# Per-channel parameters and sample states laid out by the host, and a new order of the first transfers

**Profiler page.** The page is one execution under the profiler, slowest core; times in us unless marked ns, Lnnn a source line. Parts: engine busy times, 40 slices in busy tenths (PEclk is TensorE's granted clock), DMA queues, the critical chain, the costliest instruction groups (busy, mean ns, idle before and its releaser), DMA issues.

```text
span 2417.1 us, 39323 instructions; the slowest of 8 cores (2405.0 to 2417.1 us)
## 1 busy us (share of the span) xinstructions
PE 1925.1 (80%) x12526; PEld 958.3 (40%) x12734; DVE 1189.7 (49%) x1823; ACT 996.0 (41%) x1486; POOL 500.3 (21%) x731
## 2 busy tenths in 40 slices
PE   0445677569978998998899899989988998598744
PEld 0212233344444444444444444444444444344422
DVE  1778877545355434545553554445444535522121
ACT  2665665442534345353424434452534244232120
POOL 3546654420011000101110111012011101301210
PEclk9757888759999999999999999999999999898766
DMA  6556785394624652563365247425634652565536
GB/s 142 173 157 189 213 290 171 97 131 157 181 73 145 188 148 70 188 187 87 126 201 170 62 145 232 125 84 180 208 92 118 198 149 62 175 198 171 170 111 215
DMA packets 173296, 373.18 MB, mean 154 GB/s; under 512 B 29382, under 2 KB 35398, under 8 KB 173098
## 3 DMA queue, kind: packets, MB, share of 16 engines
q1 hardware_dynamic: 142666, 282.96, 38.9%
q0 software_dynamic: 30432, 87.71, 12.7%
HBM read 324.79 MB, written 57.32 MB: 158 GB/s over the span
## 4 chain that ended last, share of the span: by engine, by line
PE 63%; DVE 14%; ACT 8%; issue 8%; DMA 3%; SPq 2%; POOL 1%; DVEq 0%; ACTq 0%; POOLq 0%
PE psum L825 25%; PE psum L852 12%; PE psum L654 8%; PE psum L766 4%; PE psum L646 4%; ACT mem_g L1237 3%; DVE mem_w L1360 3%; PE psum L729 3%; DVE mem_w L1390 2%; PE psum L704 2%; DVE mem_g L1559 2%; DVE mem_g L1444 1%; PE psum L907 1%; PE psum L725 1%; DMA mem_r<-wu_s 1%
## 5 line engine op out<-in xcount | busy, mean ns | idle before, releaser
L825 PE MATMUL psum<-mem_g,mem_r 128*128 128x512 bf16 (+1 forms) x3104 | 627.4, 356 | 25.1 <-DMA mem_r<-wu_s 10.8
L825 PEld LDWEIGHTS psum<-mem_g,mem_r 128*128 128x128 bf16 x3168 | 286.8, 99 | 349.8 <-issue 24.6
L1237 ACT ACTIVATE mem_g<-psum 128x1024 bf16<-128x1024 f32 x224 | 229.2, 1023 | 353.6 <-PE psum L704 211.8
L852 PE MATMUL psum<-mem_r,mem_g 128*128 128x512 bf16 (+1 forms) x1365 | 350.1, 396 | 20.5 <-DVE xnT L1301 9.3
L1531 DVE TENSOR_TENSOR mem_g<-mem_q,psum 128x512 bf16<-128x512 f32 (+1 forms) x198 | 123.9, 629 | 429.0 <-PE psum L825 341.8
L1196 ACT ACTIVATE mem_q<-psum 128x512 f32<-128x512 f32 (+1 forms) x198 | 108.3, 551 | 356.9 <-PE psum L825 333.1
L654 PE MATMUL psum<-xnT,mem_r 128*128 128x512 bf16 (+1 forms) x995 | 205.6, 355 | 13.3 <-DVE mem_q L1314 10.8
L852 PEld LDWEIGHTS psum<-mem_r,mem_g 128*128 128x128 bf16 (+1 forms) x1452 | 138.1, 101 | 160.0 <-issue 43.5
L729 PE MATMUL psum<-mem_g,mem_kv 128*128 128x128 bf16 x1280 | 107.7, 232 | 70.6 <-DVE mem_g L1559 48.6
L1559 DVE TENSOR_TENSOR mem_g<-mem_g,mxa 128x1024 bf16<-128x1024 bf16 x128 | 98.8, 777 | 119.2 <-ACT mem_g L1237 119.1
L654 PE MATMUL psum<-xnT,mem_g 128*128 128x512 bf16 x500 | 130.7, 422 | 24.2 <-DVE xnT L1301 9.8
(11 more groups left out here) (193 smaller groups left out, 2704.9 us busy)
## 6 DMA issues: line engine op xcount, KB each, us to landing
mem_r<-wg_s SPq DMA_DIRECT2D x198, 256.0 KB, 4.0
mem_r<-wu_s SPq DMA_DIRECT2D x198, 256.0 KB, 3.9
mem_r<-wd_s SPq DMA_DIRECT2D x198, 256.0 KB, 2.7
mem_r<-wi_s SPq DMA_DIRECT2D x160, 256.0 KB, 3.4
mem_o<-xs SPq DMA_DIRECT2D x40, 512.0 KB, 5.6
mem_g<-xs SPq DMA_DIRECT2D x32, 512.0 KB, 5.3
o_y<-mem_g SPq DMA_DIRECT2D x32, 512.0 KB, 3.3
mem_x<-xs SPq DMA_DIRECT2D x24, 512.0 KB, 4.2
```

The lines of the kernel that those rows point to most:

```text
L825: m = pe.matmul(bank(b0 + (w == "u"))[:, 0:NT], lhsT=ring[:, slot_of(n, k), kc, :], rhs=xn2T[:, kc, 0:NT], start=(kc == 0), stop=(kc == 7))
L852: m = pe.matmul(bank(Q(n) + blk)[0:bs, :], lhsT=hmid[:, f, blk * bs:(blk + 1) * bs], rhs=wd[:, (f % 2) * 512:(f % 2 + 1) * 512], start=(f ...
L1237: act.activation(out=E[g % 3], in_=bank(P(n), 2), func=AF.Exp, scale=0.125).then_inc(*act_att.on(m, "exp", g))
```

**Starting point.**

- time, median of 3 runs: 2414.19 us (2413.78 to 2415.79)
- time of the profiled execution: 2418.6 us
- its span, slowest core: 2417.1 us (cores: 2405.0 to 2417.1)
- PE busy: 1925.1 us (80%)
- VectorE (DVE) busy: 1189.7 us (49%)
- ScalarE (ACT) busy: 996.0 us (41%)
- GpSimd (POOL) busy: 500.3 us (21%)

**Computes.**

```python
xn = rmsnorm(xp, norm_mix[l])
u, gate, q, k, v = project_in(xn, w_in[l])          # 1024 -> 5 x 512
...
def lru_group(u, gate, conv_prev, h0, conv_w, conv_b, w_a, b_a, w_x, b_x, lam):
    uc, new_conv = causal_depthwise_conv(u, conv_prev, conv_w, conv_b)   # 4 taps per channel
    h, h_last = rg_lru(uc, h0, w_a, b_a, w_x, b_x, lam)                  # w_a, w_x: 8 blocks of 64 x 64
    y = h * jax.nn.gelu(gate.astype(jnp.float32))
    return y.astype(u.dtype), new_conv, h_last
...
xp = xp + merge_groups(y_lru, y_att, out_norm_lru[l], out_norm_attn[l], w_out[l])
xp = xp + swiglu(rmsnorm(xp, norm_ffn[l]), w_gate[l], w_up[l], w_down[l])
```

**Modification.** The host lays the per-channel vectors, the flag and the validity columns side by side as one array of 128 x 105 (`c_par`), and the sample's convolution and recurrence states as one of 128 x 128 (`c_smp`); each is one contiguous transfer. The 16 transfers of the gate blocks become four. The first transfers are put in a new order: parameters, identity, two blocks of x, the first weights, two more blocks, the gate blocks, the x of chunk 1, then masks and final gain. The waits of the engines for "all" constants are split: they wait for the parameters and the identity at the start, and VectorE waits for the rest just ahead of the halo loop. GpSimd starts its first three weight loads after the first weights of the sync engine have landed. The diff, without the declarations:

```diff
@@ -229,8 +208,16 @@
         rstd_m = sb("rstd_m", [128, 4])
         ssq_y = sb("ssq_y", [128, 4])
         rstd_y = sb("rstd_y", [128, 4])
-        u_s = sb("u_s", [128, 4, 4, 7])
-        h0_s = sb("h0_s", [128, 4, 4])
+
+        par = sb("par", [128, 105])
+        g_mix, g_ffn, g_o = par[:, 0:8], par[:, 8:16], par[:, 16:24]
+        cw = par[:, 24:40].rearrange("p (c j) -> p c j", j=4)
+        cb, b_a, b_x, lam = (par[:, 40 + 4 * i:44 + 4 * i] for i in range(4))
+        flag_t, valid_t = par[:, 56:57], par[:, 57:105]
+
+        smp = sb("smp", [128, 128])
+        u_s = smp[:, 0:112].rearrange("p (c s t) -> p c s t", c=4, s=4)
+        h0_s = smp[:, 112:128].rearrange("p (c s) -> p c s", c=4)
         hs_s = sb("hs_s", [128, 4, 16])
         kT_s = sb("kT_s", [128, 4, 16], BF16)
 
@@ -400,39 +388,28 @@
 
 
         def sp_setup(sp):
-            def one(out, in_):
-                sp.dma_start(out=out, in_=in_).then_inc(*const_in.on(len(const_in.seen)))
-
-            def few(out, in_):
-                sp.dma_start(out=out, in_=in_, allow_slow_non_contiguous=True).then_inc(*const_in.on(len(const_in.seen)))
-
-            sp.dma_start(out=g_mix[:], in_=norm_mix.rearrange("(c p) -> p c", p=128), allow_slow_non_contiguous=True).then_inc(*gmix_in.on(0))
+            def one(out, in_, *event):
+                sp.dma_start(out=out, in_=in_).then_inc(*const_in.on(*(event or (len(const_in.seen),))))
+
+            sp.dma_start(out=par[:], in_=c_par[:, :]).then_inc(*par_in.on(0))
+            sp.dma_start(out=ident_f[:], in_=c_ident[:, :]).then_inc(*ident_in.on(0))
+            sp_x(sp, 0, 0)
+            sp_x(sp, 0, 1)
             for kc in range(8):
                 sp.dma_start(out=ust[kc], in_=w_in[kc * 128:(kc + 1) * 128, 0:512]).then_inc(*ust_in.on(kc))
-            one(ident_f[:], c_ident[:, :])
-            sp_x(sp, 0, 0)
-            sp_x(sp, 0, 1)
-            for j in range(4):
-                few(cw[:, :, j], conv_w[j].rearrange("(c p) -> p c", p=128))
-            few(cb[:], conv_b.rearrange("(c p) -> p c", p=128))
-            few(b_a[:], lru_b_a.rearrange("(c p) -> p c", p=128))
-            few(b_x[:], lru_b_x.rearrange("(c p) -> p c", p=128))
-            few(lam[:], lru_lambda.rearrange("(c p) -> p c", p=128))
-            few(g_ffn[:], norm_ffn.rearrange("(c p) -> p c", p=128))
-            few(g_o[:, 0:4], out_norm_lru.rearrange("(c p) -> p c", p=128))
-            few(g_o[:, 4:8], out_norm_attn.rearrange("(c p) -> p c", p=128))
-            one(flag_t[:], flag[:, :])
-            one(valid_t[:], validc[:, :])
+            sp_x(sp, 0, 2)
+            sp_x(sp, 0, 3)
+            sp.wait_ge(*dve_setup.at("bd0"))
+            for w, src in enumerate((lru_w_a, lru_w_x)):
+                for h in range(2):
+                    sp.dma_start(out=bdst[w][64 * h:64 * h + 64, :, 64 * h:64 * h + 64], in_=src[h::2].rearrange("c i j -> i c j")).then_inc(*bd_in[w].on(h))
+            for blk in range(4):
+                sp_x(sp, 1, blk)
             one(m1[:], c_m1[:, :])
             one(mxa[:], c_mxa[:, :])
             one(mxf[:], c_mxf[:, :])
             one(msmp[:], c_msmp[:, :])
-            sp.dma_start(out=gfin[:], in_=norm_final[0:1, :].partition_broadcast(128)).then_inc(*const_in.on("all"))
-            sp.wait_ge(*dve_setup.at("bd0"))
-            for w, src in enumerate((lru_w_a, lru_w_x)):
-                for c in range(4):
-                    sp.dma_start(out=bdst[w][0:64, c, 0:64], in_=src[2 * c]).then_inc(*bd_in[w].on(c, 0))
-                    sp.dma_start(out=bdst[w][64:128, c, 64:128], in_=src[2 * c + 1]).then_inc(*bd_in[w].on(c, 1))
+            one(gfin[:], norm_final[0:1, :].partition_broadcast(128), "all")
 
         def sp_x(sp, n, blk):
             bs, nb, NT = tokens(n)
@@ -1254,17 +1227,18 @@
         @block.scalar
         def scalar_program(act):
             act.preload_act_table_set("natural_log_exp_and_others")
-            act.wait_ge(*gmix_in.at(0))
+            act.wait_ge(*par_in.at(0))
+            act.activation(out=cvec[:], in_=lam, func=AF.Exp, scale=-1.0).then_inc(*act_setup.on("el"))
+            act.wait_ge(*act_setup.at("el"))
+            act.wait_ge(*dve_setup.at("consts"))
+            act.activation(out=cvec[:], in_=cvec[:], func=AF.Ln, bias=one_t[:, 0:1], scale=1.0).then_inc(*act_setup.on("softplus"))
+            act_sq_x(act, 0, 0)
+            act_sq_x(act, 0, 1)
             act.wait_ge(*ust_in.at(7))
             for kc in (1, 3, 5, 7):
                 act.activation(out=wres[:, 0:4, kc, :], in_=ust[kc].rearrange("p (c d) -> p c d", c=4), func=AF.Copy, scale=g_mix[:, kc:kc + 1]).then_inc(*act_setup.on("u", kc))
-            act.wait_ge(*const_in.at("all"))
-            act.activation(out=cvec[:], in_=lam[:], func=AF.Exp, scale=-1.0).then_inc(*act_setup.on("el"))
-            act.wait_ge(*act_setup.at("el"))
-            act.wait_ge(*dve_setup.at("consts"))
-            act.activation(out=cvec[:], in_=cvec[:], func=AF.Ln, bias=one_t[:, 0:1], scale=1.0).then_inc(*act_setup.on("softplus"))
-            for blk in range(4):
-                act_sq_x(act, 0, blk)
+            act_sq_x(act, 0, 2)
+            act_sq_x(act, 0, 3)
             act.preload_act_table_set("exp_and_others")
             act_sq_x(act, 1, 0)
             act_sq_x(act, 1, 1)
@@ -1629,23 +1603,27 @@
             dve.memset(u_main[:, :, 0:3], 0.0)
             dve.memset(bdst[0], 0.0)
             dve.memset(bdst[1], 0.0).then_inc(*dve_setup.on("bd0"))
-            dve.wait_ge(*gmix_in.at(0))
+            dve.wait_ge(*par_in.at(0))
+            dve.tensor_scalar(out=b_a, in0=b_a, scalar1=0.5, scalar2=None, op0=ALU.mult)
+            dve.tensor_scalar(out=b_x, in0=b_x, scalar1=0.5, scalar2=None, op0=ALU.mult).then_inc(*dve_setup.on("consts"))
+            dve.wait_ge(*ident_in.at(0))
+            dve.tensor_copy(out=ident_b[:], in_=ident_f[:]).then_inc(*dve_setup.on("ident"))
+            for blk in range(2):
+                dve_xnb(dve, 0, blk)
+                dve_xnT(dve, 0, blk)
             dve.wait_ge(*ust_in.at(7))
             for kc in (0, 2, 4, 6):
                 dve.tensor_scalar(out=wres[:, 0:4, kc, :], in0=ust[kc].rearrange("p (c d) -> p c d", c=4), scalar1=g_mix[:, kc:kc + 1], scalar2=None, op0=ALU.mult).then_inc(*dve_setup.on("u", kc))
-            dve.wait_ge(*const_in.at("all"))
-            dve.tensor_copy(out=ident_b[:], in_=ident_f[:]).then_inc(*dve_setup.on("ident"))
-            dve.tensor_scalar(out=b_a[:], in0=b_a[:], scalar1=0.5, scalar2=None, op0=ALU.mult)
-            dve.tensor_scalar(out=b_x[:], in0=b_x[:], scalar1=0.5, scalar2=None, op0=ALU.mult).then_inc(*dve_setup.on("consts"))
-            for blk in range(4):
+            for blk in range(2, 4):
                 dve_xnb(dve, 0, blk)
                 dve_xnT(dve, 0, blk)
             dve.wait_ge(*act_setup.at("softplus"))
             dve.tensor_scalar(out=cvec[:], in0=cvec[:], scalar1=-4.0, scalar2=None, op0=ALU.mult).then_inc(*dve_setup.on("cvec"))
-            dve.wait_ge(*bd_in[0].at(3, 1))
+            dve.wait_ge(*bd_in[0].at(1))
             dve.tensor_copy(out=Wa_bd[:], in_=bdst[0]).then_inc(*dve_setup.on("bda"))
-            dve.wait_ge(*bd_in[1].at(3, 1))
+            dve.wait_ge(*bd_in[1].at(1))
             dve.tensor_copy(out=Wx_bd[:], in_=bdst[1]).then_inc(*dve_setup.on("bdx"))
+            dve.wait_ge(*const_in.at("all"))
             for n in range(8):
                 dve_halo(dve, n)
             dve_first(dve)
@@ -1827,17 +1805,15 @@
         @block.gpsimd
         def pool_program(pool):
             pool.wait_ge(*dve_setup.at("bd0"))
+            pool.wait_ge(*par_in.at(0))
+            pool_x(pool, 0, 0)
+            pool_x(pool, 0, 1)
+            pool.wait_ge(*ust_in.at(7))
             for i in range(3):
                 pool_load(pool, i)
-            for c in range(4):
-                for q in range(4):
-                    pool.dma_start(out=u_s[:, c, q, 0:3], in_=sconv[q * 3:(q + 1) * 3, c * 128:(c + 1) * 128].rearrange("j p -> p j"),
-                                   allow_slow_non_contiguous=True).then_inc(*smp_in.on(c, q))
-                pool.dma_start(out=h0_s[:, c, :], in_=slru[:, c * 128:(c + 1) * 128].rearrange("s p -> p s"),
-                               allow_slow_non_contiguous=True).then_inc(*smp_in.on(c, "h"))
-            pool.wait_ge(*const_in.at("all"))
-            for blk in range(4):
-                pool_x(pool, 0, blk)
+            pool.dma_start(out=smp[:], in_=c_smp[:, :]).then_inc(*smp_in.on(0))
+            pool_x(pool, 0, 2)
+            pool_x(pool, 0, 3)
             pool_x(pool, 1, 0)
             pool_x(pool, 1, 1)
             i = 0
@@ -1895,6 +1871,13 @@
         _NC_CACHE["nc"] = build_nc()
     nc = _NC_CACHE["nc"]
     in_maps = []
+
+    def cols(v):
+        return v.reshape(-1, 128).T
+
+    par = [cols(inp["norm_mix"][0]), cols(inp["norm_ffn"][0]), cols(inp["out_norm_lru"][0]), cols(inp["out_norm_attn"][0]),
```

(45 more changed lines are left out.)

**After the run.** Faster: a run takes 1.2% less time than it did.

| | before | after |
|---|---|---|
| time, median | 2414.99 us (4 runs) | 2386.22 us (4 runs) |
| ratio after/before, 95% interval | | 0.9879 (0.986 to 0.9899) |
| time of the profiled execution | 2418.6 us | 2386.42 us |
| its span, slowest core | 2417.1 us | 2384.9 us |
| first convolution of chunk 0 begins, median of the 8 cores (range) | 65.2 us (63.4 to 67.0) | 36.9 us (34.8 to 39.1) |

The change took 28.8 us off the median, 1.2%.

The account below looks back on a forecast made before the run. The prediction took the sync engine's queue, held by scattered loads, to bound the start and compute to bound the rest. The projection, 33 to 38 us earlier, gave 2414.2 - 35 = 2379 us, range 2371 to 2388.

Parts of the forecast that it names:

- the scattered issues bound the start: Start, sync engine's queue: four element-by-element convolution-weight loads hold the chain to the first projection for 18.49 us.
- The start of the projection, 23 to 28 us: First projection of the start: it begins at 23 to 28 us, so 33 to 38 us earlier.
- 4.3 MB at about 290 GB/s: Ahead of the last x block: 2 MB x, 2 MB weights, 0.1 MB constants; 17.5 us when starting at 2.5 us.
- 5.7 us behind the last x: Between last x block and first projection: the same 5.7 us as in the kernel before.
- the middle of the sum: Transfers up to the last x block: 17.5 us, or 22.5 us if GpSimd's 1.5 MB of weights share the rate.
- The wait for masks and final gain, "0 to 2 us": VectorE before its first convolution: masks and gain land near 30 us against 29.7 us, losing 0 to 2 us.
- the shift reaches the end whole: Behind the start: compute sets the pace, nothing is released by absolute time, so all 35 us come off the end.
- The way to slower: Sync queue at the start: four gate transfers hold it 10.88 us each, first convolution near 70 us, 2419 us; slower 0.02.

**Why the prediction was right, and where it lost 7 us.**

**The main cause.** The kernel is 28.8 us faster because the first convolution of the first chunk begins 28.3 us earlier (36.9 us in place of 65.2, medians of the cores). Before, the sync engine's queue was held from 7.94 to 34.86 us by parameter loads, most of which lie scattered, and from 37.36 to 47.51 us by 16 gate transfers. The engines waited behind them, for the constants until 42.3 us and for the last x until 55.6 us. Lines of the timeline before (start us, us, engine, instruction, idle before and its releaser):

```profile
34.43 0.43 SPq L404 DMA_DIRECT2D valid_t<-validc  x1
...
37.36 0.56 SPq L434 DMA_DIRECT2D mem_kv<-lru_w_a  x1
...
46.91 0.60 SPq L435 DMA_DIRECT2D mem_kv<-lru_w_x  x1
...
55.75 1.06 ACT L1000 ACTIVATE mem_q<-mem_o 128x1024 bf16<-128x1024 f32 x1 [1.85 <-DMA mem_o<-xs]
```

With only the host's layout changed the kernel took 2395.77 us, 0.89% less than before; with all of the change but the parameters, which were scattered again behind the x and the weights, 2397.66 us, 0.79% less; with the whole change 1.21% less. The two do not add, since both take away the same wait: one by making the loads short, the other by putting the x and the weights ahead of them. Both variants also hold the packed states of the sample, so what that packing brings by itself was not measured.

**That the scattered issues bound the start** was right. With only the host's layout changed the wait for the constants ended at 24.75 us in place of 42.27. That it is the shape of the parameter loads alone which makes them long is not shown: scattered again, but beside packed states of the sample and in the new order, the same 13 issues took 19.35 us in place of 26.92.

**The start of the projection, 23 to 28 us**, worked out from 4.3 MB at about 290 GB/s and 5.7 us behind the last x, came out: 26.4 to 27.9 us on the eight cores, 27.1 in the median, 1.6 us behind the middle of the range. Part of that is luck. The last x landed at 19.8 us in the median, as in the middle of the sum, but the middle let half of GpSimd's 1.5 MB share the rate, and the change itself held these loads back until 17.25 us; instead the DMA engines moved only 52 to 102 GB/s from 2 to 5 us, and about 290 GB/s (the mean of the slices) from 5 to 20 us. And the projection began 6.6 to 7.7 us behind the last x in place of 5.7: the third block landed while ScalarE was still scaling the weights, so the last two blocks went through together, 2.7 us apart on VectorE. With only the host's layout changed all four blocks came behind the constants, and the projection 14.25 us behind them on the slowest core; the new order does two blocks while the weights are on their way, and that is what it adds to the layout.

**The wait for masks and final gain, "0 to 2 us",** is the term that was mis-sized; it cost about 5.5 us. The sum had about 1 us for it, so with the 1.6 us above it accounts for 6 of the 7 us between the forecast, 2379 us, and the result, 2386.2 us. The prediction let the gain be issued at 22.5 us, at once when the last block is ready, and land 7.43 us later, near 30. On the slowest core that block was normalised at 25.0 us, the last x of chunk 1 and four masks took the queue for 2.9 us more, for which the sum had nothing, and the gain was issued at 27.91 us. It landed 10.95 us later, at 38.9 us, on DMA engines that had been nearly full since 6 us. Over the eight cores it was issued at 26.6 to 28.2 us and took 7.9 to 11.0 us, so the late issue is the larger part of the error. With this wait moved behind the halo loop the first convolution began at 31.3 us in place of 36.9 and the kernel took 2380.5 us: nearly the 2379 us that was forecast for the change itself.

**That the shift reaches the end whole** was right. The first FFN matmul came 30.4 us earlier and the end 28.8 us; over the kernel before, the changed one and its three variants the time moved with the first convolution within 3.5 us.

**The way to slower, that the four gate transfers hold the queue 10.88 us each,** did not come: two of them took 1.45 us and two 1.96 us to issue. What four transfers are worth against 16, with all else as changed, was not run.

**What to carry to other kernels.**

Look at what each engine waits for before its first instruction of the steady work, and put a wait where its data is first used: one wait for "all constants" makes the first step wait for data of the last one. At the start of a kernel, order the transfers by first use and make the small ones contiguous; each may bring most of the gain, so measure them apart before adding them up. A microsecond taken off the start of a pipeline whose steady part is bound by compute comes off the end, here within 3.5 us.

**What the runs showed of the hardware.**

The same four scattered loads of 2 KB held the issuing queue 18.49 us in the kernel before, one of them 10.88 us, but 6.46 us in the new order with the sample's states packed. The shape of a load alone does not set how long its issue takes. In the kernel before GpSimd issued 20 scattered loads of its own from 4.87 to 19.8 us beside them, and in the other there were none; whether this, or the place of the loads in the order, is the reason was not tried.

A transfer of the same 512 KB, the final gain, landed 5.4 us after its issue in the kernel before (4.3 to 6.5 us on the eight cores), 10.95 us in the changed one (7.9 to 11.0) and 14.25 us with only the host's layout changed (12.3 to 14.25). It goes with what was still under way when it was issued: on the same slowest cores, transfers of 0.3, 2.4 and 4.0 MB had been issued and had not landed.
